# Weights laid out per partition for the whole run, in place of one block per transfer

**Profile.** The page is one execution under the profiler, slowest core; times in us unless marked ns, Lnnn a source line. Parts: engine busy times, 40 slices in busy tenths (PEclk is TensorE's granted clock), DMA queues, the critical chain, the costliest instruction groups (busy, mean ns, idle before and its releaser), DMA issues.

```text
span 923.4 us, 10117 instructions; the slowest of 8 cores (916.1 to 923.4 us)
## 1 busy us (share of the span) xinstructions
PE 655.6 (71%) x3464; PEld 328.6 (36%) x3464; DVE 310.3 (34%) x615; ACT 212.4 (23%) x423; POOL 193.2 (21%) x171
## 2 busy tenths in 40 slices
PE   0565568879979978997966990543634629999984
PEld 0321115556626542222322330543623416433431
DVE  3201001300331101002022368997889895000003
ACT  0730041210001101020002213888707402100000
POOL 5000000000000000000000042888313374355520
PEclk9985669779999977998775785687766859999997
DMA  8999999999999999999999999999999999999992
GB/s 261 344 337 338 342 341 344 341 342 339 338 346 339 346 340 338 336 345 343 345 344 344 345 322 342 341 344 331 332 344 340 325 335 343 347 320 342 323 340 89
DMA packets 33483, 305.63 MB, mean 331 GB/s; under 512 B 6561, under 2 KB 6561, under 8 KB 7099
## 3 DMA queue, kind: packets, MB, share of 16 engines
q1 hardware_dynamic: 12909, 181.16, 57.5%
q0 software_dynamic: 19712, 121.85, 39.0%
q10 hardware_dynamic: 812, 1.97, 0.7%
HBM read 325.21 MB, written 0.52 MB: 353 GB/s over the span
## 4 chain that ended last, share of the span: by engine, by line
DMA 35%; PE 33%; DVE 12%; issue 11%; POOL 4%; ACT 3%; DVEq 1%; SPq 0%; ACTq 0%; POOLq 0%
DMA slot_pair<-weights 23%; PE ps L1236 7%; DMA gathered<-peer_v,index 7%; PE ps L1159 4%; PE ps L1215 3%; DMA gathered<-peer_u,expert 3%; DVE gathered L973 3%; PE ps L1521 2%; POOL gathered L497 2%; PE ps L1330 2%; DMA xn<-x_nat 2%; PE ps L1218 2%; POOL gathered L505 2%; PE ps L1510 2%; PE ps L1378 2%
## 5 line engine op out<-in xcount | busy, mean ns | idle before, releaser
L497 POOL DMA_INDIRECT gathered<-peer_u,expert x64 | 105.5, 1648 | 614.2 <-PE ps L1236 522.3
L1159 PE MATMUL ps<-slot_pair,cond_pad 128*32 128x512 f32 x704 | 111.6, 770 | 67.9 <-DMA slot_pair<-weights 67.9
L973 DVE SCALAR_TENSOR_TENSOR gathered<-gathered,u_twice 128x2048 f32<-128x2048 f32 x64 | 144.1, 2290 | 13.8 <-DMA gathered<-peer_u,expert 7.0
L1521 PE MATMUL ps<-gathered,w_slot 128*64 128x512 f32 x512 | 112.5, 594 | 8.7 <-DMA gathered<-peer_v,index 6.7
L505 POOL DMA_INDIRECT gathered<-peer_v,index x64 | 71.6, 1119 | 65.4 <-PE ps L1521 43.4
L1159 PEld LDWEIGHTS ps<-slot_pair,cond_pad 128*32 128x32 f32 x704 | 24.5, 127 | 130.9 <-issue 130.1
L1521 PEld LDWEIGHTS ps<-gathered,w_slot 128*64 128x64 f32 x512 | 42.7, 137 | 77.4 <-issue 77.3
L644 ACT ACTIVATE hot<-iota,minus_id 128x128 f32<-128x128 f32 x176 | 53.2, 388 | 5.7 <-DVEq L1003 2.6
L711 DVE TENSOR_TENSOR mods<-ps,mods 128x512 f32<-128x512 f32 x6 | 4.1, 691 | 121.0 <-PE ps L1159 120.3
L1110 DVE TENSOR_TENSOR z<-ps,g_row 128x512 f32<-128x512 f32 x2 | 1.4, 683 | 123.8 <-PE ps L1521 123.8
L1486 PE MATMUL ps<-hot_e,hot 128*128 128x128 f32 x128 | 20.9, 333 | 29.2 <-ACTq L647 21.3
(11 more groups left out here) (292 smaller groups left out, 758.7 us busy)
## 6 DMA issues: line engine op xcount, KB each, us to landing
slot_pair<-weights SPq DMA_DIRECT2D x84, 2048.0 KB, 21.8
gathered<-w_ada_late POOLq DMA_DIRECT2D x8, 1024.0 KB
xn<-x_nat SPq DMA_DIRECT2D x4, 1024.0 KB, 13.1
sk_t<-subkeys ACTq DMA_DIRECT2D x1, 1024.0 KB, 14.1
gathered<-peer_u,expert POOLq DMA_INDIRECT x64
gathered<-peer_v,index POOLq DMA_INDIRECT x64
x_halo_sb<-x_halo SPq DMA_DIRECT2D x1, 528.0 KB
wg<-w_gate ACTq DMA_DIRECT2D x1, 256.0 KB
```

The source lines that it names most:

```text
L497: pool.indirect_dma_start(gathered[s][:, :], None, pu_d[:, :], bass.IndirectOffsetOnAxis(ap=expert[:, j:j + 1], axis=0)).then_inc(gathered ...
L973: dve.scalar_tensor_tensor(gathered[s][:, :], gathered[s][:, :], 1.0, u2_twice[:, :], ALU.mult, ALU.mult, accum_out=dots[:, j:j + 1]).then ...
L1159: mm = pe.matmul(ps[32 * c:32 * c + 32, ADA_BANK, :], cond_pad[:, k, :], w[:, c, :], start=k == 0, stop=k == KD - 1)
L1521: mm = pe.matmul(outs[c], w_slot[:, chunk, :], gathered[s][:, c * CH:(c + 1) * CH], start=chunk == CHUNK_ORDER[0], stop=chunk == CHUNK_ORD ...
```

**Old kernel.**

| | before |
|---|---|
| time, median of 3 (lowest to highest) | 935.15 us (934.37 to 935.51) |
| span of the profiled execution, slowest core | 923.4 us |
| spans of the 8 cores | 916.1 to 923.4 us |
| PE busy | 655.6 us (71%) |
| DVE, ACT, POOL busy | 34%, 23%, 21% |
| bytes moved by one core's DMA engines | 305.63 MB, mean 331 GB/s |
| chain that ended last: DMA, PE, DVE | 35%, 33%, 12% |

**Task.**

```python
mod = cond @ w_ada[l] + b_ada[l]
sh1, sc1, g1, sh2, sc2, g2 = jnp.split(mod, 6, axis=-1)
u = _modulate(x, sh1, sc1)
y = _hybrid_mixer(u, w_in[l], b_in[l], conv_w[l], conv_b[l], mlstm_norm_w[l], w_out[l])
x = _post_norm(ALPHA * x + g1[:, None, :] * y, ln1_w[l], ln1_b[l])
u = _modulate(x, sh2, sc2)
y = _peer(u, peer_wq[l], peer_subkeys[l], peer_u[l], peer_v[l])
x = _post_norm(ALPHA * x + g2[:, None, :] * y, ln2_w[l], ln2_b[l])
```

**Patch.** The packed tensor gets one row per partition for the whole run: 168 x 8 KB and 4 KB of padding at its end, 1,380,352 bytes. Transfer n reads 16 KB of each of the 128 rows, at the same offset in each. Bytes, transfers, their order, size and destinations stay as they are; the 4 KB of padding stand once per row of the tensor, not once per row of each block. The packing by the host is no part of the time.

```diff
@@ -189,7 +189,7 @@
-    weights_d = dram("weights", [len(LOADS) // 2, P, 2 * D + PITCH_PAD])
+    weights_d = dram("weights", [P, len(LOADS) * D + PITCH_PAD])
@@ -428,7 +428,7 @@
-                sp.dma_start(slot_pairs[s // 2][:, :, :, :].rearrange("p i k c -> p (i k c)"), weights_d[n // 2, :, 0:2 * D]).then_inc(pair_in[s // 2], 16)
+                sp.dma_start(slot_pairs[s // 2][:, :, :, :].rearrange("p i k c -> p (i k c)"), weights_d[:, n * D:(n + 2) * D]).then_inc(pair_in[s // 2], 16)
@@ -1584,8 +1584,8 @@
-    shared["weights"] = np.stack([load(*name) for name in LOADS]).reshape(len(LOADS) // 2, 2, P, D).transpose(0, 2, 1, 3).reshape(len(LOADS) // 2, P, 2 * D)
-    shared["weights"] = np.pad(shared["weights"], ((0, 0), (0, 0), (0, PITCH_PAD)))
+    shared["weights"] = np.stack([load(*name) for name in LOADS], 1).reshape(P, len(LOADS) * D)
+    shared["weights"] = np.pad(shared["weights"], ((0, 0), (0, PITCH_PAD)))
```

**Effect.** Change in run time: -0.34%.

| | before | after |
|---|---|---|
| time, median of 22 each (lowest to highest) | 935.43 us (932.27 to 951.65) | 931.79 us (929.86 to 936.12) |
| ratio after to before, 95% interval | | 0.9966 (0.9952 to 0.9980) |
| span of the profiled execution, slowest core | 923.4 us | 929.6 us |
| spans of the 8 cores | 916.1 to 923.4 us | 924.7 to 929.6 us |
| PE busy | 655.6 us (71%) | 665.4 us (72%) |

The change made the kernel 0.34% faster, or about 3.2 us. The two columns of bytes belong to different cores: the slowest was core 2 before and core 0 after, and core 0 moved 306.33 MB and core 2 305.63 MB in both kernels, as each core gathers experts of its own.

The account below looks back on a forecast made before the run. The prediction took the DMA engines as the bound: 176.2 MB of weights at 340 GB/s take 518 us, at most 2 us more with the new spacing, so no measurable change, 936 us; range 929 to 955 us.

Parts of the forecast that it names:

- DMA stays busy to the end and every per cent of the weight stream's rate is worth about 5.2 us: Weight stream and after: engines stay full, so the stream's 518 us pass to the end nearly whole, 1% about 5.2 us.
- the kernel is bound by its DMA engines: From 130 to 430 us: engines open 0.99 to 1.00 of the time at 340 to 341 GB/s, TensorE below them.
- distance costs nearly nothing: Weight stream: far rows read as fast as packed blocks, since the gather at 560 to 700 us moves 339 GB/s.
- 2 us at most: Weight stream: loss if it fell to the gather's 339 GB/s, 520 in place of 518 us.
- no change that can be measured: Whole kernel: expected time 936 us; within 0.2% had chance 0.43.
- The term of the stream's gain: Weight stream: no gain in the expected 936 us; faster by over 0.2% had chance 0.17.
- the bad spacing of 20 KB: Weight stream: old spacing itself bad, wide one gives GB/s back, end near 930 us; faster by over 0.2%, chance 0.17.
- one regular spacing may be worse than another: Weight stream: regularly spaced rows read together can hit the same part of memory, for all 84 transfers and all cores.
- the rival told: Weight stream: regular spacing slows it to 330 GB/s (-3%), 534 us, 951 us in all; slower had chance 0.40.

Follow-up runs that it names:

- the padded spacing: The changed kernel with its rows padded from 4 KB to 332 KB, 1.716 MB apart: ratio 1.0000; its weight stream alone, three passes: 1583.92 us, mean of the cores.

**Why the prediction was wrong.**

The main cause of the measured outcome, as far as it was shown, is the rate at which the memory serves the weight stream. With all computing left out, the same 84 transfers of 2 MB took 5.3 us less in three passes (1553.7 against 1559.0 us, mean of the cores) when their rows stood 1.38 MB apart, which is 1.8 us for the one pass of the kernel. On the same chip the whole kernel showed 1.1 us of it in the mean of its cores (921.1 against 922.3 us). The time is the slowest core's, and that one came in 1.9 us earlier there and 5.0 us earlier on another chip, because it also lay closer to the mean (2.6 in place of 3.3 us, and 3.2 in place of 5.3 us). This second part was not shown to come from the layout: rows 1.716 MB apart narrowed the gap as well (to 2.7 us) and gained nothing (ratio 1.0000), and where the gap shrank most, the slowest core of the kernel before had a granted clock of 0.80 to 0.81 in 9 of 10 executions, below the mean of 0.82. How the 3.2 us of the main measurement divide is not known, as its spans before are not on record and the stream alone was not timed beside it.

Point by point:

- That DMA stays busy to the end and every per cent of the weight stream's rate is worth about 5.2 us: not contradicted. The stream alone changed by 0.34%, which by this sum is 518 us times 0.34%, or 1.8 us; the kernel on the same chip moved by 1.1 us in the mean of its cores, with a standard error of 0.2 us.
- That the kernel is bound by its DMA engines: wrong in what it names. The fastest reads of 16 KB take 0.61 us, which on 16 engines would be 16 x 16,384 B / 0.61 us = 430 GB/s, and the engines got 340: their mean read took 0.76 us, with the computing and without it, while the profile showed the engines 0.99 to 1.00 busy. So something behind the engines kept them waiting. A busy DMA engine says that a read is open, not that the engine is the limit. Two cores of a pair that went slow together with all computing left out (1588.1 and 1587.4 us, the others 1575.9 to 1578.4) point to a limit that a pair shares. The Trainium skill names one in "HBM Reference", Specifications (TRN2): the two cores of a pair share one stack with about 716 GB/s. The trace is near it: from 130 to 530 us cores 0 and 1 moved 344 and 343 GB/s in the kernel before, together 687 GB/s. (The 353 GB/s that the page of the kernel before gives for the memory's reads counts 325.21 MB that the instructions asked for, on every core alike; the engines moved 305.63 MB.)
- That distance costs nearly nothing, since a gather of scattered 8 KB rows ran at 339 GB/s beside the blocks' 340: right in size, as all three spacings of the stream alone lie within 0.6% of each other on one chip (1574.9 to 1583.9 us). The step that failed came after it: "2 us at most" was taken as the bound of one side, the loss, and "no change that can be measured" (936 us) as what follows from it. The term of the stream's gain stood at nothing, and alone it measured 1.8 us. The comparison of two rates in whole GB/s can't see 0.3%, and the gain's side was there as well, named in the prediction as the bad spacing of 20 KB and put at 930 us; any gain over 0.2% had a chance of 0.17. The time came out at 931.8 us, inside a range of 929 to 955 us that was eight times as wide as the effect, and the ratio of 0.9966 lies clear of 1.
- That one regular spacing may be worse than another: borne out, but not at the size of the rival told, a loss of 3% by the new layout. On one chip the stream alone gained 0.34% from it, and on a second it lost 0.26%. Rows 1.716 MB apart lost 1.6 us a pass to rows 1.380 MB apart, with nothing else in the kernel.
- Not thought of: that the sign can change from one chip to another. On a second chip the stream alone took 4.1 us more from long rows than from blocks (1579.0 against 1574.9 us), and there the changed kernel with 32 unread rows more took what the kernel before took (ratio 1.0015, 0.9987 to 1.0043).

What stays open: why the second chip turned the sign of the stream, and whether that goes with the chip or with where in its memory the tensor lay, as each kernel of the stream alone had one set of four executions on a chip; whether the changed kernel itself gains there, as the kernel timed on it had a larger tensor; and whether the other place of the expert tables has a part in the full kernel's gain beside the stream's. It needn't have, as the padded spacing lost the same 1.5 to 1.6 us with and without tables behind it, but those two numbers are from two chips, and 32 unread rows, which put the tables back, left no gain on the second. Nor was it shown what in the memory makes the reads uneven, or how the gap between the cores shrinks; that the gap is the pairs' own rate is suggested by the stream's spans and was not isolated.

**What to carry to other kernels.**

When a stream runs at the rate of the memory, the spacing of its rows can move the time by some tenths of a per cent, in either direction, and two spacings a quarter apart can differ as much as blocks and long rows do. Among such layouts choose by other needs, and time them on several chips before calling a gain one. This holds for the three spacings that were timed, 5, 337 and 419 times 4 KB, all of them odd multiples; no other was tried. Read a full DMA share together with the fastest single read: if that would give a much higher rate (here 430 against 340 GB/s), the limit probably lies behind the engines, here in the memory. Compare small effects only between kernels that ran on the same chip, and look at the mean of the cores beside the slowest, and at the slowest core's granted clock beside that of the others.

**What the runs showed of the hardware.**

The kernel before took 927.4, 933.6 and 928.9 us on three chips, and the stream alone 1563.2 and 1580.0 us on two of them (1.1%): the rate of the stream differed more from chip to chip than between layouts on one chip (0.6% at most). Rows 1.38 MB apart made the single reads of 16 KB more even on both chips (the slowest hundredth from 1.49 to 1.34 us and from 1.48 to 1.36 us) and yet speeded the stream up on one and slowed it down on the other. And with no computing at all, a pair of cores could be 11 us of 1580 us slower than the other three pairs, a different pair in different executions of one program.
